# An encoder block on 8 cores: w_out's casts in the gaps of the attention, x1's sums ahead of the MLP's low parts, paired turns, squares in natural layout, and another tail

## The diff under test

DVE takes the low parts of OUT+1, OUT+2 and OUT+3 earlier, among row maxima and copies, and all others of w_out one place earlier too; ACT takes the casts of OUT+3 to OUT+7 earlier. ACT calls for the table of the root by a small activation before the cast of UP[0], and takes the roots behind that cast. `square_y` writes in natural order, and `sum_squares` reads with the stride. DVE takes UP[0]'s low part after group B's part of x1 instead of ahead of the inverse of the root, and the sums of x1 stand ahead of the low parts of UP[0] + 3 and + 4. TensorE takes group B's mean square before the last piece of group B, and turns x1 in two pairs of steps. In the tail, the square of the last group is made on DVE and the first group's store is issued by ACT.

```diff
@@ SyncE
-            for i in (2, 0, 1):
+            for i in (2, 1):
@@ TensorE
             out_b(2)
+            mean_square(GRP_B)
             out_b(3)
-            mean_square(GRP_B)
             mean_square(GRP_A)
...
-                    if h == 1 and j >= 2:
-                        turn_x1(j - 2)
+                    if h == 1 and j == 1:
+                        turn_x1(0)
+                        turn_x1(1)
...
-            up(0, lambda k: turn_x1(2 + k) if k < 2 else None)
+            def turn_rest(k):
+                if k == 1:
+                    turn_x1(2)
+                    turn_x1(3)
+
+            up(0, turn_rest)
@@ ScalarE
-                nc.scalar.activation(square[:, g, :].rearrange("p (q j) -> p j q", j=4),
-                                     y[:, half_cols(1 - g)].rearrange("p (j q) -> p j q", j=4),
-                                     ACT.Square).then_inc(y_sq_ready, 1)
+                nc.scalar.activation(square[:, g, :], y[:, half_cols(1 - g)], ACT.Square).then_inc(y_sq_ready, 1)
...
             exponents(4)
+            split(OUT + 3)
             exponents(5)
...
             keep_turned(8)
-            split(OUT + 3)
             yT_high(GRP_B)
+            split(OUT + 4)
             keep_turned(10)
-            split(OUT + 4)
+            split(OUT + 5)
             keep_scale(GRP_A)
-            split(OUT + 5)
+            split(OUT + 6)
             yT_high(GRP_A)
             square_y(GRP_B)
             square_y(GRP_A)
-            splits(OUT + 6, OUT + 8)
+            split(OUT + 7)
+            nc.scalar.activation(table_load[:, 0:1], eps[:, :], ACT.Sqrt)
+            split(UP[0])
             root_y(GRP_B)
             root_y(GRP_A)
-            splits(UP[0], UP[0] + 4)
+            splits(UP[0] + 1, UP[0] + 4)
...
-                if n == UP[0] + 5:
+                if n == UP[0] + 6:
                     x1T_high(2)
                     x1T_high(3)
...
-            for i, (c0, n, bank) in enumerate(LAST):
+            for i, (c0, n, bank) in enumerate(LAST[:2]):
...
+            act.wait_ge(yo_ready[0], 1)
+            act.dma_start(y_out[:, c0:c0 + n], yo[:, c0:c0 + n]).then_inc(y_stored, 16)
@@ VectorE
-                nc.vector.reduce_sum(y_sum[:, g, :], square[:, g, :].rearrange("p (q j) -> p q j", j=4), AX_X).then_inc(
+                nc.vector.reduce_sum(y_sum[:, g, :], square[:, g, :].rearrange("p (j q) -> p q j", j=4), AX_X).then_inc(
...
             split(OUT)
+            split(OUT + 1)
             prep_low(PREP_QA, flat(qT_lo[:, :, :]), flat(qT_hi[:, :, :]))
...
             invert_sums(GRP_B)
+            split(OUT + 2)
             keep_turned(3)
             widen_inverses(GRP_B)
             row_maxes(5)
-            split(OUT + 1)
+            split(OUT + 3)
             keep_turned(5)
...
             finish_x1(0)
             split(UP[0] + 1)
             x1T_low(0)
             x1T_low(1)
+            split(UP[0] + 2)
             finish_x1(1)
-            splits(UP[0] + 2, UP[0] + 4)
+            split(UP[0] + 3)
             x1T_low(2)
+            split(UP[0] + 4)
             x1T_low(3)
...
+            c0, n, bank = LAST[2]
+            dve.wait_ge(x2_ready, len(LAST))
+            nc.vector.tensor_tensor_reduce(yo[:, c0:c0 + n], x1[:, c0:c0 + n], x1[:, c0:c0 + n], scale=1.0, scalar=0.0,
+                                           op0=ALU.mult, op1=ALU.add, accum_out=out_ms[:, 2:3]).then_inc(
+                                               out_ms_ready, 1)
```

More of the change, by code:

```diff
@@ L1281, in _, with invert_root @@
             scale_y(GRP_B)
-            keep_turned(9)
             invert_sums(GRP_A)
             widen_inverses(GRP_A)
-            split(OUT + 2)
+            keep_turned(9)
+            yT_low(GRP_B)
+            split(OUT + 4)
             keep_turned(11)
-            yT_low(GRP_B)
-            split(OUT + 3)
+            split(OUT + 5)
             scale_y(GRP_A)
-            split(OUT + 4)
+            split(OUT + 6)
             yT_low(GRP_A)
-            split(OUT + 5)
             sum_squares(GRP_B)
             sum_squares(GRP_A)
[L1295 to L1299, removed]
+            split(OUT + 7)
+            def invert_root(g):
+                dve.wait_ge(y_rms_ready, g + 1)
+                nc.vector.reciprocal(y_rstd[:, g:g + 1], y_rms[:, g:g + 1]).then_inc(y_rstd_ready, 1)
+            invert_root(GRP_B)
             dve.wait_ge(tok_landed, 16)
@@ L1305, in _ @@
                                                x1[:, half_cols(h)], ALU.mult, ALU.add).then_inc(x1_part, 1)
-            dve.wait_ge(y_rms_ready, 2)
-            nc.vector.reciprocal(y_rstd[:, 1:2], y_rms[:, 1:2]).then_inc(y_rstd_ready, 1)
+            invert_root(GRP_A)
+            split(UP[0])
             dve.wait_ge(y_rstd_ready, 2)
@@ L1344, in uT_low @@
                                             ALU.subtract).then_inc(uT_lo_ready, 1)
-            for n in range(UP[0] + 4, PIECES):
+            for n in range(UP[0] + 5, PIECES):
                 split(n)
```

## The computation

```python
h = rms_norm(x, g_attn); proj = h @ w_in
ya = global attention, 8 query heads over 2 key heads, rotary   # group A
yb = neighbourhood attention, 8 heads, window 8 x 16, bias      # group B
y = concat(rms_norm(ya, ga), rms_norm(yb, gb))
x = x + y @ w_out
u = square(relu(rms_norm(x, g_mlp) @ w_up))     # 1024 -> 4096
x = x + u @ w_down                              # 4096 -> 1024
return rms_norm(x, g_final)
```

## Baseline

| | |
|---|---|
| median of 3 runs | 193.01 us (192.15 to 194.29) |
| the profiled execution | 193.36 us |
| its span on the slowest core (7) | 191.6 us |
| spans of the other cores | 189.5 to 190.3 us |
| PE busy | 179.8 us, 94% of the span |
| DVE busy | 156.2 us, 82% |
| ACT busy | 148.3 us, 77% |
| DMA moved | 52.56 MB, mean 274 GB/s |

### Profiler output for the unedited kernel

One profiled execution on the slowest core, in us unless ns is written; L12 is line 12 of the kernel. 1 busy time (PEld: TensorE's weight loads), 2 busy tenths in 40 slices (PEclk: granted clock), 3 DMA queues, 4 the chain that ended last, 5 costly groups with the idle time before them and its releaser, 6 DMA issues.

```text
span 191.6 us, 2741 instructions; the slowest of 8 cores (189.5 to 191.6 us)
## 1 busy us (share of the span) xinstructions
PE 179.8 (94%) x984; PEld 147.3 (77%) x984; DVE 156.2 (82%) x209; ACT 148.3 (77%) x225; POOL 4.9 (3%) x10
## 2 busy tenths in 40 slices
PE   7899799999979999999799999999999999999980
PEld 7799568788847667887578888888888888888880
DVE  0479975789687898998999999999969998599521
ACT  3599647969469869899579999998799778986112
POOL 0000003100000000000000000000000000000130
PEclk9999999999999999999999999999999999999999
DMA  5999999999999999639999999999999999950003
GB/s 144 235 294 302 315 306 329 314 304 310 323 334 313 293 308 370 227 82 277 299 323 350 303 352 326 330 346 318 294 311 350 365 321 337 327 227 2 3 0 110
DMA packets 16158, 52.56 MB, mean 274 GB/s; under 512 B 1680, under 2 KB 2064, under 8 KB 16144
## 3 DMA queue, kind: packets, MB, share of 16 engines
q1 hardware_dynamic: 16144, 52.38, 85.6%
HBM read 51.85 MB, written 0.52 MB: 273 GB/s over the span
## 4 chain that ended last, share of the span: by engine, by line
PE 60%; DMA 14%; DVE 11%; ACT 7%; SPq 4%; issue 2%; ACTq 0%; DVEq 0%
PE ps L538 16%; PE ps L540 16%; PE ps L539 16%; DMA w_raw<-w_out 9%; DMA w_raw<-xkv 5%; DVE w_lo L1087 4%; PE ps L639 3%; SPq L493 2%; PE ps L805 2%; SPq L510 2%; ACT w_hi L871 2%; ACT x_hi L886 1%; DVE x_sq L1098 1%; PE ps L651 1%; PE ps L621 1%
## 5 line engine op out<-in xcount | busy, mean ns | idle before, releaser
L1087 DVE TENSOR_TENSOR w_lo<-w_raw,w_hi 128x1024 fp32r<-128x1024 f32 (+1 forms) x58 | 62.5, 1112 | 7.3 <-ACT w_hi L871 6.5
L871 ACT CAST w_hi<-w_raw 128x1024 fp32r<-128x1024 f32 (+1 forms) x58 | 54.1, 963 | 11.7 <-DMA w_raw<-w_in 8.2
L1087 DVE TENSOR_TENSOR late_lo<-late_raw,w_hi 128x1024 fp32r<-128x1024 f32 x24 | 28.0, 1223 | 4.3 <-ACT w_hi L871 4.2
L538 PE MATMUL ps<-w_hi,uT_hi 128*128 128x512 f32 (+1 forms) x72 | 26.7, 371 | 0.0
L540 PE MATMUL ps<-w_hi,uT_lo 128*128 128x512 f32 (+1 forms) x72 | 26.4, 367 | 0.0
L871 ACT CAST w_hi<-late_raw 128x1024 fp32r<-128x1024 f32 x24 | 24.2, 1054 | 2.7 <-PE ps L540 2.7
L538 PE MATMUL ps<-w_hi,x1T_hi 128*128 128x512 f32 x64 | 25.4, 397 | 0.5 <-DVE x1T_lo L1326 0.5
L540 PE MATMUL ps<-w_hi,x1T_lo 128*128 128x512 f32 x64 | 25.0, 391 | 0.0
L539 PE MATMUL ps<-w_lo,x1T_hi 128*128 128x512 f32 x42 | 16.4, 389 | 0.0
L539 PE MATMUL ps<-late_lo,uT_hi 128*128 128x512 f32 (+1 forms) x44 | 15.9, 362 | 0.0
L540 PEld LDWEIGHTS ps<-w_hi,uT_lo 128*128 128x128 f32 x72 | 13.5, 188 | 2.4
(11 more groups left out here) (152 smaller groups left out, 332.7 us busy)
## 6 DMA issues: line engine op xcount, KB each, us to landing
w_raw<-w_up SPq DMA_DIRECT2D x21, 512.0 KB, 18.6
late_raw<-w_down SPq DMA_DIRECT2D x19, 512.0 KB, 13.9
w_raw<-w_in SPq DMA_DIRECT2D x16, 512.0 KB, 16.5
w_raw<-w_down SPq DMA_DIRECT2D x13, 512.0 KB, 16.6
w_raw<-w_out SPq DMA_DIRECT2D x8, 512.0 KB, 19.2
w_raw<-xkv SPq DMA_DIRECT2D x8, 384.5 KB, 9.0
early_raw<-w_up SPq DMA_DIRECT2D x6, 512.0 KB, 13.1
late_raw<-w_up SPq DMA_DIRECT2D x5, 512.0 KB, 10.1
```

Of the source, the lines that this page charges most:

```text
L538: nc.tensor.matmul(out, a_hi, b_hi, start=first, stop=False, skip_group_check=shared)
L871: ins = nc.scalar.copy(hi(n), raw(n))
L1087: ins = nc.vector.tensor_tensor(lo(n), raw(n), hi(n).bitcast(F32), ALU.subtract)
```

## A guess before measuring

TensorE's products were taken to bound the kernel, except in a 1.53 us hole and the tail. Gains of 1.28 (MLP start) and 0.25 (tail) sum to 1.53: 191.8 from the profiled 193.36, 191.5 against the median 193.01; range 190.8 to 192.5.

## Measured

The kernel now needs 0.86% less time.

The changed kernel takes 191.52 us (median of 22 runs), the kernel before 193.04 (22 runs), 1.5 us more. The ratio is 0.9914, 95% interval 0.9897 to 0.9931, which is 1.7 us of 193: 0.9% less, and inside the 1% that counted as no change. A repetition gave 0.9923 (0.991 to 0.9937). The medians take in executions in which whole dies were granted a lower clock and the ratios leave them out, and in four experiments (the squares taken back, the sums at double price, the first runs of the single turns and of the old tail) the clock fell in the MLP, to 0.81 at the lowest, so of these the argument rests on distances that end before it, on cores granted 1.00 up to there.

What follows compares the result with a forecast made beforehand.

Steps and rivals of the forecast that it cites:

- What bounds the kernel: TensorE works back to back; time counts only in its 1.53 us hole at x1's turns or in the tail.
- The squares: Squares of y: natural write saves ACT 1.0 us; DVE's strided sums cost 0.6 to 1.2 each, both hidden.
- The new stall: Last value products: TensorE waits 0.16 us for DVE's copy of block 11, behind low part OUT+4; bounds 0 and 0.4.
- The start of the MLP: First MLP product at 92.39 instead of 93.67, 1.28 us earlier; bounds 0.9 and 1.5.
- What is late next: In up(0), DVE's low part UP0+5 ready at 99.76, wanted at 99.84: 0.08 us in hand, no stall counted.
- The pairs: Turns of x1 paired on TensorE: may save 0.05 to 0.1 us of change-over each, left out of the sum.
- The tail: After the last product: 0.13 us from the square on DVE, 0.12 from ACT's store; 0.25 total, bounds 0.1 to 0.57.
- issue-bound reading: Output stores: by the issue rows alone, the tail would give 0.57 us; part of the third rival, chance 0.25.
- The dear read: Rival: DVE's strided sums delay TensorE at the mean squares from 1.45 us each; chance 0.08, over 1% slower 0.04.
- the moved hole: Rival: sums are earlier, but something else before x1's turns ends last; 192.2 if 1.2 us later; chance 0.05.
- DVE late at UP[0]+5: Rival: stalls of 0.3 to 0.6 us more at UP0+5 or block 11, 191.8 to 192.1; chance 0.22.
- The third rival: No new stall (0.16), paired turns save 0.1, issue-bound tail gives 0.57: 2.1 us gained, 190.9; chance 0.25.

Runs made afterwards that it cites:

- the sums at double price: Changed kernel with each of DVE's two sums of squares of y done a second time into a spare tile; first x1T product 1.09 us later after the turn of the queries.
- block 11's copy first: Changed kernel with DVE's low part of w_out piece OUT+4 behind its copy of block 11 instead of ahead; 190.83 us, ratio 0.9927 to the kernel before.

## Afterwards

### Why the prediction held, and where it missed

The forecast was 191.5 and the median is 191.52. That nearness is in part luck. The sum forecast 1.53 us of gain, where the medians differ by 1.52 and the ratio gives 1.66; and in the sum one term was mis-sized and one was missing, and they cancel.

*What bounds the kernel.* Right. TensorE's waits ahead of the MLP are what changed, and the MLP took the same 75.05 us from the first turn of u on.

*The squares.* ACT's price fell to 0.62 as reckoned. DVE's strided read costs 1.0 per sum, inside the bounds of 0.6 to 1.2. The Trainium skill ("SBUF — State Buffer", section "Door 1: The DMA port swizzle") has a penalty for each access to a new 16-byte line; the row agrees in that there is a price, with 1086 ns against 681 for the same sum over contiguous terms; that the lines are its cause is not shown. At this price it is hidden, and the doubled sums show where it stops being so.

*The new stall.* 0.16 predicted, 0.17 measured; removing it gave 0.23.

*The start of the MLP.* 1.28 predicted, 1.31 measured, with each station close on the way (scores 0.34 later than in the run before): mean square of B at 84.95 (84.53 + 0.34 was 84.87), first paired turn at 90.89 (90.86), first MLP product at 92.71 (92.73). Two small misses cancel in it. With block 11's copy first, the distance is 31.75, which is the old one less the hole (33.29 - 1.53 = 31.76): the stall cost 0.23 and not 0.16, and the 0.09 for a second change between single-column and wide products isn't there once pairs of turns are in place.

*What is late next.* 0.08 was to be in hand at UP[0]+5. Nothing was: the low part starts at 98.70 and is ready at 99.92, and the product that follows 100.01 comes 0.29 later where 0.23 is usual, a cost of 0.06. But the prediction overlooked that the kernel before was late too, one piece earlier, at UP[0]+4: there the product that follows 99.72 comes 0.34 later, a cost of 0.11, and it is gone in the changed kernel. Before (core 7), a load of weights on TensorE waits for the low part that stands in DVE's queue from 98.45:

```profile
99.72 0.19 PEld L538 LDWEIGHTS ps<-w_hi,x1T_hi 128*128 128x128 f32 x1 [0.26 <-DVE w_lo L1087]
```

After (core 4):

```profile
99.96 0.19 PEld L538 LDWEIGHTS ps<-w_hi,x1T_hi 128*128 128x128 f32 x1 [0.22 <-DVE early_lo L1096]
```

*The pairs.* The prediction set "0.05 to 0.1" aside for fewer change-overs and left it out. From the first x1T product to the first turn of u it is 0.15 less. Of that, 0.07 is the first product itself, which no longer follows a wait and a turn (0.23 to the next in place of 0.30), and 0.05 is the late low part just told, 0.11 before and 0.06 after; about 0.03 is left over. The pair of turns inside up(0) saves nothing: before, each turn and the product behind it took 0.45, 0.90 for the two places; after, the pair and the product behind it take 0.67, and the product that no longer follows a turn 0.23, which is 0.90 again. Nor did the prediction see what the single turns would meet on DVE: 1.64 us.

*The tail.* The term that was mis-sized: 0.25 reckoned. The square on DVE gave 0.07 and not 0.13: 0.10 lies between the accumulator's read (185.94) and the root (186.04), where I had taken a hop of 0.05. The store issued by ACT was to give 0.12 by a shorter transfer; the transfer is 0.11 shorter at the median, but the time behind the root is only 0.05 less at the median, with a spread of 0.65, and it is longer in the changed kernel where the two were run side by side. All of the output, 0.524 MB, went within 1.75 us before; in the changed kernel it goes within 1.65:

```profile
187.85:189.50 1.65, 0.00 (x0) 0.00 (x0) 0.00 (x0) 0.00 (x0) 0.00 (x0) 0.50 0.89 318
```

So the issue-bound reading is refuted: the last issue ends 0.5 earlier behind the root, and no gain of that size came. The transfer-bound one is right about the transfer. What the prediction left out is the 0.7 to 1.4 us between the last busy slice and the end, which neither explains. By the distances up to the last root the gain is 1.31 + 0.15 + 0.07 = 1.53, of which the prediction had 1.28 and 0.13.

*The rivals.* The dear read and the moved hole did not come. DVE late at UP[0]+5 came as 0.06 of its 0.3 to 0.6. The third rival, no stall and an issue-bound tail, is refuted in both halves.

### What to carry to other kernels

When TensorE waits for a small result, look at what stands ahead of the instruction that makes it, in its own queue: here one low part of 1.15 us, wanted only at the MLP's first product, was 0.95 of the 1.31 us by itself. Moving casts into an engine's idle time is free only if nothing behind them is wanted at once; a copy that had 0.5 in hand became a stall of 0.17 for the price of one exchanged line. And an order on one engine and the places of the turns on another must be changed together, since DVE's new order without the pairs lost 1.64 us against the changed kernel, more than the whole change gains.

### What I had not expected of the hardware

DVE's sum of four terms costs 1086 ns when the terms lie 512 bytes apart and 681 when they lie together; ACT's square costs 1140 when it writes with a stride of four floats and 622 when it writes in order. Moving the stride from the one to the other takes 1.04 from ACT's two squares and adds 0.81 to DVE's two sums.

The distance between two instructions of one core repeats to 0.04 us, from core to core and from run to run of a kernel (31.97 to 32.01 in both profiles of the changed kernel). The time behind the last root varies by 0.65. The slowest core of a profile is up to 2.3 us late by the landing of one piece of w_in, for which ACT's cast waits 2.86 us on core 4 (2.29 on core 7 before). A change of 0.2 us can be proved by a distance, and not by the timed ratio.
